# Turning more tiles in 32 by 32 squares on VectorE instead of with matmuls on TensorE: x's second half and the convolution's input and result

## What was changed

1. **x's second half.** For every layer but the first, VectorE turns it too: `rest_of_x` (after the add: `turn_half` with b=1, 16 transposes of 32x256, then `take_half` for tiles 4 to 7, then the mean), and `first_pair` waits for tiles 4 to 7 in place of turning.
2. **The convolution's gated input.** After slab 3 VectorE turns p_conv straight into uT with 16 transposes of 32x128 (`squares_of`). The factor 0.5 goes into the add of the bias after the convolution.
3. **Its result.** After slab 29 VectorE turns branch into yT with 16 transposes, ScalarE copies obT_hi[0] from that, VectorE waits for the copy and subtracts obT_lo[0]. TensorE no longer turns either.
4. **Order.** The last half of kind one's w_down is cut 4, 4, 4, 4, 2, 4 in place of 4, 4, 4, 4, 4, 2. The first half of mix2 is turned in the middle of slab 34 (`WITHIN2`) in place of after 33. GpSimd rotates the queries before it waits for the block of the keys. The first up blocks take one wait in another order. At the end row 0 is scaled and row 1's gain is applied in another order.

```diff
+DOWN1 = ([(n, min(n + 4, FF1 // P)) for n in range(0, FF1 // P, 4)],
+         [(0, 4), (4, 8), (8, 12), (12, 16), (16, 18), (18, 22)])
-         17: 1, 18: 1, 19: 1, 20: 1, 21: 1, 23: 1, 24: 1, 26: 2, 27: 1, 29: 1, 33: 1, 36: 1}
+         17: 1, 18: 1, 19: 1, 20: 1, 21: 1, 23: 1, 24: 1, 26: 2, 27: 1, 29: 1, 36: 1}
+WITHIN2 = 34
...
                 product(a[0], hT_hi, hT_lo, range(0, 4), NB, True, False, next_of_first)
-                turn_rest()
+                if by_tiles:
+                    turn_rest()
                 a.append(open_block())
                 product(a[1], hT_hi, hT_lo, range(0, 4), NB, True, False)
-                all_turned()
+                if by_tiles:
+                    all_turned()
+                else:
+                    pe.wait_ge(half_lo, q.next("half"))
+                rest = None if by_tiles else at_half(lambda: pe.wait_ge(half_lo, q.next("half")))
                 for b in range(2):
-                    product(a[b], hT_hi, hT_lo, range(4, 8), NB, False, True)
+                    product(a[b], hT_hi, hT_lo, range(4, 8), NB, False, True, None if b else rest)
...
-                pe.wait_ge(dve_ready, q.next("dve"))
-                turn_group([(p_conv[:, r, c * P:(c + 1) * P], c * SEQ + r * P) for c in range(2) for r in range(R)])
...
-                pe.wait_ge(conv_out, q.next("conv"))
-                turn_conv()
...
-                            pe.wait_ge(turn_free, group["conv"] + 2)
+                            pe.wait_ge(conv_lo, l + 1)
...
-                    for opened in first:
-                        hidden(*opened, range(4 + 2 * g, 6 + 2 * g))
+                    hidden(*first[0], range(4 + 2 * g, 6 + 2 * g))
+                hidden(*first[1], range(4, KT))
...
+            def rest_of_x(xT, gain):
+
+                read_out(q.now("blk"))
+                square_x(1)
+                take_half(xT, gain, 4)
...
-                    take_hi(obT_hi[0][:, :, :])
+                    act.wait_ge(conv_turned, l + 1)
+                    act.copy(obT_hi[0][:, :, :], yT[:, :, :]).then_inc(conv_hi, 1)
...
+            def rest_of_x(xT, gain):
+
+                turn_half(xT, 0, QUADS * QUADS, 1)
+                take_half(xT, gain, 4)
+                mean_x()
...
+                def squares_of(src, dst):
+
+                    for at in range(QUADS * QUADS):
+                        here, there = (slice(k * QUAD, (k + 1) * QUAD) for k in divmod(at, QUADS))
+                        ins = dve.transpose(dst(there, here), src(here, there))
+                    return ins
...
+                    step(squares_of(lambda here, there: p_conv[here, :, 0:256].rearrange("p r (c t) -> p c r t", c=2)
+                                    [:, :, :, there],
+                                    lambda there, here: uT[there, :, TAPS - 1:].rearrange("p c (r t) -> p c r t", r=R)
+                                    [:, :, :, here]))
...
-                    take_lo(obT_lo[0][:, :, :], obT_hi[0][:, :, :])
+                    dve.wait_ge(conv_out, l + 1)
+                    squares_of(lambda here, there: branch[here, :, :].rearrange("p r (c t) -> p c r t", c=2)[:, :, :, there],
+                               lambda there, here: yT[there, :, :].rearrange("p c (r t) -> p c r t", r=R)[:, :, :, here]
+                               ).then_inc(conv_turned, 1)
+                    dve.wait_ge(conv_hi, l + 1)
+                    dve.tensor_tensor(obT_lo[0][:, :, :], yT[:, :, :], obT_hi[0][:, :, :].bitcast(F32),
+                                      ALU.subtract).then_inc(conv_lo, 1)
...
-                pool.wait_ge(acc_free, q.next("blk", 3) + 2)
+                pool.wait_ge(acc_free, q.next("blk", 2) + 2)
                 for r in range(R):
                     a, b = qB[:, r, :, 64:80], qB[:, r, :, 80:96]
                     rotate(r, a, b, a, b, True)
+                for r in range(R):
+                    if r == 0:
+                        pool.wait_ge(acc_free, q.next("blk") + 2)
                     hold(pool)
```

More of the change, by code:

```diff
@@ L459, in _ @@
                 for b in range(2):
-                    for k0 in range(0, 22, 4):
-                        slab(*rows(w["w_down"], k0, min(4, 22 - k0), b * NB, NB))
+                    for begin, end in DOWN1[b]:
+                        slab(*rows(w["w_down"], begin, end - begin, b * NB, NB))
             for l in q.layers(dict(slab=len(KTS2))):
@@ L625, in first_pair @@
                     pe.wait_ge(turn_free, q.now("turn"))
-                    q.next("half", 2)
+                    q.next("half", 4)
                 else:
@@ L677, in _ @@
             turn_group([(crows[0:65, l, :], l * 65) for l in range(DEPTH)])
-            for l in q.layers(dict(slab=len(KTS1), blk=BLOCKS1, turn=TURNS1, scores=16, dve=9, half=2, hid1=PAIRS1)):
+            for l in q.layers(dict(slab=len(KTS1), blk=BLOCKS1, turn=TURNS1, scores=16, dve=9, half=4, hid1=PAIRS1), dict(turn=2)):
                 projection = [q.now("blk") + n for n in range(len(COLS1) + 1)]
@@ L837, in _ @@
                     a = open_block()
-                    for n in range(6):
-                        kts = range(4 * n, min(4 * n + 4, FF1 // P))
+                    for n, (begin, end) in enumerate(DOWN1[b]):
                         if b == 0:
                             pe.wait_ge(hid1_lo, turned_blocks + n + 2)
-                        slab_product(a, hid1T_hi, hid1T_lo, kts, NB, n == 0, n == 5)
+                        slab_product(a, hid1T_hi, hid1T_lo, range(begin, end), NB, n == 0, n == 5)
             pe.wait_ge(consts_in, 16)
-            for l in q.layers(dict(slab=len(KTS2), blk=BLOCKS2, turn=TURNS2, scores=12, pool=2, dve=6, hid=UPS,
-                                          scaled=12, conv=1, out=3, half=2)):
+            for l in q.layers(dict(slab=len(KTS2), blk=BLOCKS2, turn=TURNS2, scores=12, pool=2, dve=5, hid=UPS,
+                                          scaled=12, out=3, half=4)):
                 projection = [q.now("blk") + n for n in range(len(COLS2) + 3)]
@@ L1002, in product @@
                 def product(*args):
-                    slab_product(*args)
-                    for _ in range(PLAN2.get(next(slabs), 0)):
+                    s = next(slabs)
+                    slab_product(*args, *([at_half(lambda: next(attention))] if s == WITHIN2 else []))
+                    for _ in range(PLAN2.get(s, 0)):
                         next(attention)
@@ L1221, in _ @@
             loop4 = dict(slab=4, used=4, blk=2, **{f"in{s}": 16 for s in range(RING)})
-            for l in q.layers(per1):
+            for l in q.layers(per1, dict(turn=2, half=-1)):
                 ahead = iter(KTS1[AHEAD:] + KTS1[:AHEAD])
@@ L1704, in take_model, with turn_half @@
                 ins.then_inc(turn_free, 1)
-            def turn_half(xT, first, end):
+            def turn_half(xT, first, end, b=0):
                 if first == 0:
                     dve.wait_ge(acc_free, q.now("blk") + 2)
+                    dve.wait_ge(half_lo, q.now("half") + 4)
                 for at in range(first, end):
```

103 lines of the change are left out of this document (58 added, 45 removed).

## What the kernel has to compute

```python
# first kind, twice
h = rms_norm(x, attn_norm_g[l]);  proj = h @ w_in[l]          # 1024 -> 3584
x = x + concat([retention(...), diff_attention(...)]) @ w_out[l]
h = rms_norm(x, ffn_norm_g[l])
x = x + (silu(h @ w_gate[l]) * (h @ w_up[l])) @ w_down[l]     # 2816 wide
# second kind, twice
h = rms_norm_2(x, g_mix);  ... = split(h @ w_in)              # 1024 -> 2468
out_a, out_b, out_c = three attentions
u = d_val * sigmoid(d_gate)
u = causal depthwise convolution of u over 31 rows, 256 channels, + b_dw
out_d = silu(layer_norm(u))
proj = einsum('bsnc,ncd->bsnd', stack(out_a..out_d), w_branch)
x = x + sum(sigmoid(h @ w_gate + b_gate) * proj) @ w_o
x = x + square(relu(rms_norm_2(x, g_ffn) @ w_up)) @ w_down    # 4096 wide
```

## The kernel as it stood

| | before |
|---|---|
| median of 3 runs | 1425.27 us (1424.47 to 1425.45) |
| the profiled execution | 1424.83 us |
| its span, first to last instruction | 1423.0 us |
| TensorE busy (matmuls) | 1411.5 us, 99% |
| VectorE busy | 1050.7 us, 74% |
| ScalarE busy | 746.8 us, 52% |
| GpSimd busy | 97.7 us, 7% |
| granted TensorE clock, mean | 0.999 of full speed |
| mean DMA rate | 181 GB/s |

### Profiler output for the unedited kernel

How to read it: one execution, slowest core, us unless ns; L and a number is a source line. 1 busy time by engine, 2 the same in 40 slices (tenths; PEclk the granted TensorE clock), 3 DMA queues, 4 the chain that set the end, 5 groups by cost and what they waited for, 6 DMA issues and landing times.

```text
span 1423.0 us, 18986 instructions
## 1 busy us (share of the span) xinstructions
PE 1411.5 (99%) x6889; PEld 1173.3 (82%) x6889; DVE 1050.7 (74%) x1429; ACT 746.8 (52%) x978; POOL 97.7 (7%) x117
## 2 busy tenths in 40 slices
PE   9999999999999999999999999999999999999997
PEld 7788888888788888888888888888888888888886
DVE  6966788876956788756899878756477998687542
ACT  6665544445855444446764455534366554555431
POOL 1111000002111000000310000000002200000001
PEclk9999999999999999999999999999999999999999
DMA  9533765554435655545455656555554556665550
GB/s 339 178 119 119 236 197 189 189 193 148 167 103 176 212 188 184 205 153 197 156 168 174 217 190 207 193 191 178 177 191 147 178 166 203 204 209 187 189 180 30
DMA packets 172583, 257.12 MB, mean 181 GB/s; under 512 B 8518, under 2 KB 90323, under 8 KB 172384
## 3 DMA queue, kind: packets, MB, share of 16 engines
q1 hardware_dynamic: 169152, 248.84, 52.5%
q10 hardware_dynamic: 3168, 6.73, 1.5%
q0 software_dynamic: 192, 0.59, 0.1%
HBM read 255.08 MB, written 1.05 MB: 180 GB/s over the span
## 4 chain that ended last, share of the span: by engine, by line
PE 95%; POOL 1%; DVE 1%; issue 1%; ACT 1%; DMA 0%; ACTq 0%; POOLq 0%; DVEq 0%
PE bank L536 24%; PE bank L538 24%; PE bank L537 24%; PE bank L1053 8%; PE bank L1052 4%; PE bank L582 3%; PE bank L565 1%; PE bank L567 1%; PE bank L566 1%; PE bank L733 1%; POOL cst L2428 1%; PE bank L910 1%; PE bank L690 1%; PE bank L716 1%; PE bank L1055 1%
## 5 line engine op out<-in xcount | busy, mean ns | idle before, releaser
L1670 DVE TENSOR_TENSOR w_lo<-w_raw,w_hi 128x2048 fp32r<-128x2048 f32 (+1 forms) x246 | 536.2, 2184 | 148.1 <-ACT w_hi L1115 145.0
L1115 ACT CAST w_hi<-w_raw 128x2048 fp32r<-128x2048 f32 (+1 forms) x246 | 446.6, 1824 | 208.8 <-PE bank L538 185.2
L536 PE MATMUL bank<-w_hi,hT 128*128 128x512 f32 (+1 forms) x1056 | 416.4, 394 | 0.0
L538 PE MATMUL bank<-w_hi,hT 128*128 128x512 f32 (+1 forms) x1056 | 410.9, 389 | 0.0
L537 PE MATMUL bank<-w_lo,hT 128*128 128x512 f32 (+1 forms) x1056 | 410.4, 389 | 0.0
L536 PEld LDWEIGHTS bank<-w_hi,hT 128*128 128x128 f32 x1056 | 198.7, 188 | 41.9 <-issue 3.0
L538 PEld LDWEIGHTS bank<-w_hi,hT 128*128 128x128 f32 x1056 | 198.5, 188 | 41.1
L537 PEld LDWEIGHTS bank<-w_lo,hT 128*128 128x128 f32 x1056 | 198.8, 188 | 38.5
L1053 PE MATMUL bank<-hT,w_hi 128*128 128x512 f32 x512 | 178.2, 396 | 0.2
L1052 PE MATMUL bank<-hT,w_lo 128*128 128x256 f32 x448 | 125.1, 279 | 0.0
L1053 PEld LDWEIGHTS bank<-hT,w_hi 128*128 128x128 f32 x512 | 94.3, 188 | 21.0 <-DVE sum L2295 0.9
(11 more groups left out here) (276 smaller groups left out, 1622.8 us busy)
## 6 DMA issues: line engine op xcount, KB each, us to landing
w_raw<-in_w_gate SPq DMA_DIRECT2D x108, 512.0 KB, 3.9
w_raw<-in_w_up SPq DMA_DIRECT2D x108, 512.0 KB, 4.6
w_raw<-in_w_down SPq DMA_DIRECT2D x104, 512.0 KB, 4.4
w_raw<-in_w_in SPq DMA_DIRECT2D x86, 512.0 KB, 4.5
w_raw<-in_w_out SPq DMA_DIRECT2D x16, 512.0 KB, 4.1
w_raw<-in_w_branch SPq DMA_DIRECT2D x32, 256.0 KB, 2.8
w_raw<-in_w_o SPq DMA_DIRECT2D x16, 512.0 KB, 4.7
bgate<-in_b_gate ACTq DMA_DIRECT2D x16, 256.0 KB, 3.3
```

Of the source, the lines that this page charges most:

```text
L536: pe.matmul(o, hi[:, kt, rows_of(r)], w_hi[:, s, j, 0:cols], start=begin, stop=False)
L538: mm = pe.matmul(o, lo[:, kt, rows_of(r)], w_hi[:, s, j, 0:cols], start=False, stop=end)
L1115: act.copy(w_hi[:, s, 0:kts, :], w_raw[:, s, 0:kts, :]).then_inc(hi_ready, 1)
L1670: dve.tensor_tensor(w_lo[:, s, 0:kts, :], w_raw[:, s, 0:kts, :], w_hi[:, s, 0:kts, :].bitcast(F32), ALU.subtract).then_inc(lo_ready, 1)
```

## Measured

New time over old: 1.0030, so close to no change.

| | before | after |
|---|---|---|
| median of 8 runs each | 1425.29 us (1424.33 to 1425.67) | 1429.3 us (1428.20 to 1431.12) |
| ratio after / before | | 1.0030, 95% interval 1.0021 to 1.0038 |
| profiled execution, its span | 1424.83, 1423.0 us | 1428.20, 1426.4 us |

What follows compares the result with a forecast made beforehand. TensorE looked binding (busy 1411.5 of 1423.0 us), but VectorE's fixed-order queue was tight at three places; +0.2 +0.7 +0.2 + 2 x 0.95 - 2 x 0.3 - 0.5 = +1.9 us gave 1427.1 us, range 1422.0 to 1430.0.

Steps and rivals of the forecast that it cites:

- Conv result: Both layers of kind two: VectorE's result squares delay gate 6 and slab 33's split; +0.95 us a layer including the mix turn.
- The steps up to the gate: VectorE before gate 6: squares 5.04, wait for ScalarE's copy 0.6, low part 0.68; gate 6 comes 2.9 us late.
- what is late next: After gate 6: slab 33's split ends at 805.55, TensorE waits about 1.2 us; slab 34's w_lo is in time.
- Layer starts: Kind one layer 1, kind two layers 0 and 1: VectorE's squares make later work late; +0.2, +0.7, +0.2 us.
- slab 3's stall: Kind two's start: slab 3's w_lo comes at 643.0 against 642.4, a possible 0.6 us stall, not added to a later one.
- GpSimd's order: Rotating queries before waiting for the keys' block removes TensorE's wait for the key copy: -0.3 us a layer.
- Order of the up blocks: First up blocks of kind two: the order of `hidden` has no stall to remove, 0 us.
- The end: Row 0 squared and scaled before the last product, so ScalarE's last issue loses a half-width scaling and a root: -0.5 us.
- Mix turn: Moved into the middle of slab 34, it loses its stall: 0.26 us off a layer, inside the result's +0.95.
- The squares cost more: Rival, slower: conv squares take longer than 0.315 us each, a middling 0.35 giving 1429.4 us; chance 0.22.
- The cover holds: Rival, faster: VectorE's queue isn't what ends last, TensorE keeps all it loses, 1419.0 us; chance 0.14 for below 1422.4.
- The Trainium skill's rule: TensorE for 128x128 transposes: about 0.115 us each there against 0.9 to 1.26 us on VectorE ahead of awaited work.

Runs made afterwards that it cites:

- Experiments 5: Kernel after with gated input and result turned by TensorE again, plus ScalarE casting one slab before waiting for GpSimd's root at layer starts: 1420.02 us, ratio 0.9967.
- 7: Kernel before, with only ScalarE casting one slab ahead of its wait for GpSimd's root at layer starts: 1425.29 us against 1425.25, ratio 0.9999.
- experiment 8: Kernel after with gated input and result turned by TensorE again, and the first two up blocks of kind two in the old order: 1422.78 us.
- the early cast: Edit: ScalarE casts one slab before waiting for GpSimd's root at layer starts; with gated input and result turned by TensorE again, 1420.02 us.
- mended, 10: Whole change with ScalarE casting one slab before the root, and slab 32's split moved into VectorE's wait for ScalarE's copy: 1423.71 us, ratio 0.9989.
- experiment 2: Kernel after with the gated input turned by TensorE again, the result's squares staying on VectorE: 1428.06 us.
- experiments 4: Kernel after with slab 32's split moved into VectorE's wait for ScalarE's copy of the turned result: 1426.93 us.

## Afterwards

### Why the prediction was right and where it was not

The forecast was slower, and the time lies in its range; by segments the loss is 2.1 us larger than forecast, as the sum of errors in both directions. The term of the convolution's result came out 3.5 us too small and the others together 1.45 us too large, so that the time lies in the range is partly luck; that the sign is right is not, since the deciding term had its sign from a late gate 6, which is what the trace shows, though not from what that gate holds up.

- **Conv result: this term failed.** Forecast +0.95 a layer, measured +2.24 and +3.17. The steps up to the gate were exact: squares 5.04 (measured 5.04), ScalarE's copy 0.6 (0.69), gate 6 at 2.9 late (801.80 against 799.07, with 0.11 of head start: 2.84). The step that failed is "what is late next": I went on to slab 33's w_lo (forecast: a TensorE wait of 1.2 us there) and judged TensorE by its weights alone. Gate 6 is also the instruction that empties the PSUM bank of slab 32, which TensorE wants 2.7 us before slab 33. The margins of w_lo that I had laid out hold nothing on banks. It could have been read off: gate 6 ended there at 799.07 + 1.41 = 800.48, and B6's first product, 12 products ahead of 804.31, was due at 801.59, a margin of 1.1 us. 2.84 - 1.1 gives 1.7; of the other 0.6 of the 2.32, 0.49 is the group of turning products that no longer stands ahead of B6. (The term's own sum is 1.25 - 0.26 = 0.99 where the forecast has 0.95; that changes nothing here.)
- **The clock.** The forecast has no price for what a stall does to the products behind it: 0.9 us in one of the two places in this profile.
- **Layer starts.** Forecast +0.2, +0.7, +0.2; measured +0.03, +0.33, -0.09. The mechanism is right but for one step: casts resumed at 638.09 with a head start of 0.55, so 638.64 for the forecast 638.7; slab 3's stall 0.51 for 0.6; no idle time before softening; TensorE waits for probabilities. In kind one the tight point is the turning of the queries, as said, but there TensorE's wait is for ScalarE's copy of them (0.5 us, at 357.98), and slab 7's split is in time. Experiments 5 and 7 show the cause of the lateness, the root in front of the casts. Three sizes were 0.2 to 0.4 too large. (The forecast's 0.15 us of slack in the earlier trace rows is 0.06 by the rows: 666.85 + 0.55 = 667.40.)
- **GpSimd's order.** Forecast -0.3 a layer, measured +0.10. The wait went as said and gave the 0.3 (0.33); that VectorE is slower beside GpSimd, 0.43 a layer, was missing.
- **Order of the up blocks.** Forecast 0, since the order "has no stall to remove"; measured -0.42 and -0.38 (experiment 8). That was a misreading: the same list as the earlier trace rows has the wait of TensorE's weight loads for VectorE's sum, 0.9 us in two places, next in size behind the key copy. It is a wait for a bank, like the one that the result's term missed.
- **The end.** Forecast -0.5, measured -1.12: ScalarE's last issue came 0.65 sooner after the last add, and from it to the end of the span it was another 0.46 less (3.24 for 3.70). No run undoes this part alone, so what made it larger is read from the trace and not shown.
- **Mix turn** (part of the result's segment). Forecast -0.26, measured -0.32 in every kernel without result squares.
- **The rivals.** A square takes 5.04 / 16 = 0.315 us, as forecast. "The squares cost more" is out. "The cover holds" is out for the result; for x's second half it becomes true as soon as the early cast is in. The Trainium skill's rule (VectorE: DVE Perf Modes, Rules for kernel authors), TensorE for a 128x128 transpose, decides rightly for the result (6.6 us, or 3.7 mended) and wrongly for x's second half with the early cast, which gains 2.5 us on VectorE.

In sum, in the order kind one, kind two's layer starts, result and mix turn, GpSimd, up blocks, end: +0.03 +0.33 -0.09 +5.41 +0.20 -0.80 -1.12 = +3.96 against +0.2 +0.7 +0.2 +1.9 -0.6 0 -0.5 = +1.9.

Left open: what decides whether the clock falls after the same 2.32 us of idle time; which runs of the kernel after had how many falls (only one has a trace). The mean clocks suggest it: the profiled run with one fall has 0.998, experiment 2's with two has 0.997, and the five runs of the kernel after at 0.997 (1429.06 to 1431.12) have a median of 1429.44, the three at 0.998 (1428.20 to 1429.71) one of 1428.43; but its slowest, 1431.12, isn't explained by that. x's second half and the mix turn were also not undone alone: their sizes are read from segments. And it is open whether the result's squares would fit with slab 33's block ahead of B6; no run has that order.

### What to carry to other kernels

When an engine's queue gets longer at one place, list everything that the instructions behind it release: not only the operands they make but the banks and buffers they empty, and take the earliest of those due times. A part that loses may only stand in a late queue: find what the queue waits for (here ScalarE stood 2 us for a root that its next cast didn't need), mend that and measure again, because the same squares went from +1.2 us to nothing. And split a change into its parts before judging it: here one part cost 6.6 us, another 1.2, and they hid 3.8 us of gain; the version with x's half and the gated input on VectorE, the result on TensorE, the early cast and GpSimd's old order runs at 1419.66 us, ratio 0.9963 to before (with GpSimd's new order 1420.04, which the medians can't tell from it).

### What the runs showed of the hardware

- After an idle time of TensorE of 2.32 us in a full stream the granted clock fell to half for some 3 us in three of the four such places that have a trace, and stayed at 1.00 in the fourth; after 1.66 us (experiments 4 and 10) it fell in none of four. In the kernel after the fall begins 1.3 us after TensorE has resumed at 1199.66; in experiment 2's profile it begins 0.7 us after (layer 0) and 0.2 us before (layer 1), so it has to be looked for behind the idle time too.
- GpSimd and VectorE are slower beside each other: four operations of GpSimd took 1.72 us while VectorE mostly idled or read PSUM, and the same four for the next rows, 2.7 us later and beside VectorE's work, 3.65 us; VectorE took 2.80 us for 2.45 and 2.41 us for 2.28. The Trainium skill (Perfetto Trace Analysis, Optimizing Scalar/DVE Operations) says that the two share a read port; these rows agree that they are slower together.
